# A decoder trunk step: expert weights in 2 MB loads, part of the down projection in fp32, expert visits in another order

## The chip, the cores and the metric

The kernel runs on one core of a Trainium2 chip. The metric is the device time of one execution in microseconds (us). PE is the matrix engine, ACT the scalar, DVE the vector engine, POOL GpSimd; SP only issues transfers.

## The reference

Two layers of a hybrid decoder trunk for 256 prompt rows and 8 sample rows (264 rows of 1024). Each layer is a mixer (input projection, three branches: pooling, convolution, linear recurrence; merged by gates; output projection) and an FFN: dense SwiGLU in layer 0, experts in layer 1. The expert part is what the change touches:

```python
logits = (xt @ router).astype(jnp.float32)
top_vals, top_idx = lax.top_k(logits, TOP_K)          # 2 of 8
gates = jax.nn.softmax(top_vals, axis=-1)
...
for e in range(N_EXPERTS):
    y_e = swiglu(xt, w_gate[e], w_up[e], w_down[e])   # (silu(x @ g) * (x @ u)) @ d
    y = y + combine[:, e:e + 1] * y_e.astype(jnp.float32)
```

Gate and up are 1024 x 3584, down 3584 x 1024, all fp32: 42 MiB an expert, 336 MiB for eight. All arithmetic is fp32.

## The kernel before, in words

**Products in fp16 parts.** Every weight is split: ACT writes the high part (`w_hi`, fp16, scaled by 64), DVE the rest (`w_lo = 64 w - w_hi`, L2274 and L2277). Activations are split too. PE sums three fp16 products (`mm3`, L859 to L861). Two input pieces of each mixer (`AS_LANDED`) go to PE in fp32 as they lie, in one matmul per tile (L972).

**Pieces and slots.** The unit is a piece of 1 MiB: 128 partitions x 2048 fp32. Six slots hold the split pieces. At step m of a visit ACT makes the high half of piece m + 6, which waits until PE has used piece m (the slot), and DVE makes its low half right after.

**The expert stage.** The experts are visited one after the other, ordered by their number of tokens (`PLACES`, `CAP_OF`): a visit has `CAPS[v]` slots, 64 to 128. If an expert has more tokens, a further round follows; in the profiled run there is one round of eight visits. A visit has 42 pieces. The hidden width is 7 chunks of 512, in blocks of 2, 2, 2 and 1 chunks. For each block come its gate pieces, its up pieces, then the down pieces of the block before. A gate or up piece of a block of two chunks holds two tiles of 128 input rows by 1024 columns, that of the last block four by 512; a down piece holds 256 rows of 1024. Between blocks ACT takes the silu of gate, DVE multiplies by up (L2292), and both split the product (L1686, L2312). PE also gathers the next visit's tokens by a one-hot product (ahead of the last two down pieces), and adds the last visit's outputs back (`scatter`, added to `z` by DVE, L2268).

**Loads.** SP issues all of them in order (L646): one of 1 MiB per piece, into 14 homes in turn (`RING = 14`): the six stage slots and eight stretches of SBUF that the mixers no longer need. The load of piece n waits until the low half of piece n - 14 is made (`lo_done`). In the first visit `new_home` names what each home waits for.

**The turn from mixer to experts.** The first six expert pieces are split during the second mixer's last steps. ACT's program has the first expert piece (L1350) just ahead of the eight splits of the merged branches (L1565); DVE makes the low part of each (L1926), and PE's output projection needs them. Then come norm, routing (top 2, ranks, sorting of experts) and the first gather.

## Time and profile before

| | |
|---|---|
| median of 3 runs | 1504.56 us (1502.7 to 1506.28) |
| profiled execution, first to last instruction | 1504.0 us |
| PE busy | 1418.1 us (94%) |
| DVE busy | 1331.8 us (89%) |
| ACT busy | 1107.7 us (74%) |
| moved from HBM | 460.79 MB, 308 GB/s over the span |

The page cuts the span into 40 equal slices of 37.6 us. The expert loads run from slice 16 to the end of slice 39. Busy times of PE are modelled from pipelined matmuls and are high; starts are exact, so the step from one matmul to the next is the better measure of one.

### The profile page before, as it was taken

What the parts mean: (1) busy time and instruction counts of PE and PEld (TensorE: products, weight loads), DVE (VectorE), ACT (ScalarE), POOL (GpSimd) and SP (SyncE); (2) the same over time, 40 slices, a digit from 0 to 9 for tenths busy, and PEclk for the clock granted to TensorE, in tenths of its full rate; (3) what the DMA queues carried; (4) which work ended last, traced back from release to release, by engine and by line L of the source; (5) the groups of instructions that cost most, each with busy time, mean ns of one, the idle gap of its engine ahead of it and who ended that gap; (6) DMA issues with size and microseconds to landing.
All of it is one profiled execution on the core that took longest, in us unless ns stands there. A gap on an engine that the chain in (4) does not pass through costs nothing.

```text
span 1504.0 us, 40039 instructions
## 1 busy us (share of the span) xinstructions
PE 1418.1 (94%) x17659; PEld 1161.2 (77%) x17659; DVE 1331.8 (89%) x1324; ACT 1107.7 (74%) x1036; POOL 111.0 (7%) x160
## 2 busy tenths in 40 slices
...
GB/s 316 237 168 155 162 235 219 141 183 236 171 180 141 172 87 270 345 304 380 405 413 392 412 411 397 411 409 394 411 407 410 412 406 411 411 401 410 411 396 132
DMA packets 141347, 464.86 MB, mean 309 GB/s; under 512 B 8234, under 2 KB 10410, under 8 KB 126800
## 3 DMA queue, kind: packets, MB, share of 16 engines
...
q8 instruction: 141, 2.31, 0.6%
...
HBM read 460.79 MB, written 2.89 MB: 308 GB/s over the span
## 4 chain that ended last, share of the span: by engine, by line
PE 56%; DVE 29%; DMA 5%; issue 4%; ACT 3%; POOL 1%; SPq 1%; DVEq 0%; ACTq 0%
PE ps L859 17%; PE ps L860 17%; PE ps L861 17%; DVE w_lo L2274 13%; DVE w_lo L2277 6%; ACT w_hi L1655 2%; PE ps L972 2%; DMA x<-in_moe_w_gate 2%; DMA stage<-in_w_in 2%; DMA stage<-in_moe_w_up 1%; DVE w_lo L1746 1%; POOL x L786 1%; DVE arena L2292 1%; DVE arena L2312 1%; SPq L646 1%
## 5 line engine op out<-in xcount | busy, mean ns | idle before, releaser
L861 PE MATMUL ps<-arena,w_lo 128*128 128x128 f16 (+7 forms) x3952 | 568.9, 215 | 13.7 <-issue 13.6
L859 PE MATMUL ps<-arena,w_hi 128*128 128x128 f16 (+7 forms) x3952 | 569.1, 215 | 13.4 <-issue 6.6
L860 PE MATMUL ps<-arena,w_hi 128*128 128x128 f16 (+7 forms) x3952 | 569.1, 215 | 11.3 <-issue 11.3
L859 PEld LDWEIGHTS ps<-arena,w_hi 128*128 128x128 f16 x3952 | 388.3, 100 | 28.9 <-issue 16.9
L860 PEld LDWEIGHTS ps<-arena,w_hi 128*128 128x128 f16 x3952 | 388.2, 100 | 25.1 <-issue 16.5
L861 PEld LDWEIGHTS ps<-arena,w_lo 128*128 128x128 f16 x3952 | 388.2, 100 | 12.8 <-issue 6.9
L859 PE MATMUL ps<-xhl,w_hi 128*128 128x264 f16 x1120 | 312.0, 279 | 11.8 <-DVE w_lo L1746 4.6
L860 PE MATMUL ps<-xhl,w_hi 128*128 128x264 f16 x1120 | 311.9, 278 | 0.0
L861 PE MATMUL ps<-xhl,w_lo 128*128 128x264 f16 x1120 | 311.8, 278 | 0.0
L1746 DVE SCALAR_TENSOR_TENSOR w_lo<-stage,w_hi 128x2048 f16<-128x2048 f32 (+1 forms) x95 | 210.5, 2236 | 81.7 <-ACT w_hi L1352 81.4
L1352 ACT ACTIVATE w_hi<-stage 128x2048 f16<-128x2048 f32 (+1 forms) x95 | 174.5, 1853 | 88.1 <-PE ps L861 75.3
L2274 DVE SCALAR_TENSOR_TENSOR w_lo<-stage,w_hi 128x2048 f16<-128x2048 f32 x84 | 190.5, 2282 | 4.2 <-ACT w_hi L1655 4.0
L1655 ACT ACTIVATE w_hi<-stage 128x2048 f16<-128x2048 f32 x84 | 173.9, 2099 | 14.8 <-PE ps L861 10.5
L859 PE MATMUL ps<-w_hi,arena 128*128 128x512 f16 (+6 forms) x448 | 172.4, 385 | 8.3 <-DVE arena L2312 7.4
L860 PE MATMUL ps<-w_lo,arena 128*128 128x512 f16 (+6 forms) x448 | 171.8, 383 | 0.0
L861 PE MATMUL ps<-w_hi,arena 128*128 128x512 f16 (+6 forms) x448 | 171.4, 383 | 0.0
L2274 DVE SCALAR_TENSOR_TENSOR w_lo<-mixer_only,w_hi 128x2048 f16<-128x2048 f32 x63 | 142.6, 2282 | 10.6 <-ACT w_hi L1655 10.6
L1655 ACT ACTIVATE w_hi<-mixer_only 128x2048 f16<-128x2048 f32 x63 | 130.4, 2093 | 10.7 <-PE ps L861 7.0
L859 PEld LDWEIGHTS ps<-xhl,w_hi 128*128 128x128 f16 x1120 | 110.4, 99 | 33.2 <-DVE w_lo L1746 4.7
L2277 DVE SCALAR_TENSOR_TENSOR w_lo<-stage,w_hi 128x2048 f16<-128x2048 f32 x56 | 126.5, 2282 | 1.9 <-ACT w_hi L1657 1.7
L860 PEld LDWEIGHTS ps<-xhl,w_hi 128*128 128x128 f16 x1120 | 110.4, 99 | 18.1
L861 PEld LDWEIGHTS ps<-xhl,w_lo 128*128 128x128 f16 x1120 | 110.5, 99 | 17.4
(345 smaller groups left out, 1937.1 us busy)
## 6 DMA issues: line engine op xcount, KB each, us to landing
stage<-in_moe_w_up SPq DMA_DIRECT2D x57, 1024.0 KB, 14.0
stage<-in_moe_w_down SPq DMA_DIRECT2D x56, 1024.0 KB, 14.4
stage<-in_w_in SPq DMA_DIRECT2D x43, 1024.0 KB, 5.5
mixer_only<-in_moe_w_up SPq DMA_DIRECT2D x39, 1024.0 KB, 13.1
stage<-in_moe_w_gate SPq DMA_DIRECT2D x33, 1024.0 KB, 8.4
arena<-in_moe_w_gate SPq DMA_DIRECT2D x32, 1024.0 KB, 13.4
mixer_only<-in_moe_w_gate SPq DMA_DIRECT2D x24, 1024.0 KB, 13.7
x<-in_moe_w_down SPq DMA_DIRECT2D x16, 1024.0 KB, 14.8
```

The costliest lines, as they stand in the source:

```text
L646: sp.dma_start(dst, src).then_inc(landed(n)[0], 16)
L786: nc.gpsimd.tensor_scalar(x[:, j, :], z[:, j, :], 1.0, vec_d(g, l, j), ALU.mult, ALU.add).then_inc(S["x_pool"], 1)
L859: mm(out, ah, bh, start=start, stop=False, skip_group_check=True)
L860: mm(out, ah, bl, start=False, stop=False, skip_group_check=True)
L861: return mm(out, al, bh, start=False, stop=stop, skip_group_check=True)
L972: t = mm(bank(names_[j])[:, 0:T], home(piece)[:, k * width + j * P:k * width + (j + 1) * P], x[:, kk, :], start=(kk == 0), stop=(kk == KT ...
L1352: fn(w_hi[:, n % SLOTS, 0:tiles * width], home(n)[:, 0:tiles * width], ACT.Copy, scale=WS).then_inc(S["hi_done"], 1)
L1655: fn(paired(w_hi, n), as_loaded(n), ACT.Copy, scale=WS).then_inc(S["hi_done"], 1)
L1746: V.scalar_tensor_tensor(w_lo[:, sl, 0:tiles * width], home(n)[:, 0:tiles * width], WS, w_hi[:, sl, 0:tiles * width], ALU.mult, ALU.subtra ...
L2274: V.scalar_tensor_tensor(paired(w_lo, n), as_loaded(n), WS, paired(w_hi, n), ALU.mult, ALU.subtract).then_inc(S["lo_done"], 1)
L2277: V.scalar_tensor_tensor(w_lo[:, n % SLOTS, :], home(n), WS, w_hi[:, n % SLOTS, :], ALU.mult, ALU.subtract).then_inc(S["lo_done"], 1)
L2292: V.scalar_tensor_tensor(h_e[:, 0:len(cs), 0:4 * cap], ps[:, 2:2 + len(cs), 0:4 * cap], 1 / WS, silu_e[:, 0:len(cs), 0:4 * cap], ALU.mult, ...
```

## The change

Three things, which need each other in the code.

1. **Loads.** A load is 2 MiB or 1.5 MiB, 23 a visit instead of 42 (`LOADS`), into seven homes of 2 MiB. Gate and up are cut by columns into a side of 2048 (blocks 0 and 1) and one of 1536 (blocks 2 and 3); a load holds 256 input rows of a side. A down load holds one chunk, 512 rows. A piece stays 1 MiB and takes its part out of one or two loads (`halves_of`); so the order of the pieces changes too, blocks 0 and 1 taking turns. A home is filled again when the last piece that reads it is done (`LAST_OF`). ACT splits a piece with one instruction per load; DVE with one per tile of rows, so two or four of 1024 or 512 elements instead of one of 2048.
2. **fp32 down.** In visits 1, 3 and 6 the last six pieces, the down pieces of blocks 2 and 3, aren't split: PE multiplies them in fp32 out of their homes with the fp32 product.
   The steps that handle the hidden chunks have fixed places: DVE's products (`hidden`) at steps 13, 15, 33 and 35 of a visit, each waiting for PE's last up piece of the block, its low parts (`hidden_lo`) at 14, 16, 34 and 36 (the last two not in the fp32 visits), its additions to `z` at 9 and 13; ACT's silus at 5, 7, 20 and 30. The gather for the next visit comes after piece 35 instead of piece 39.
3. **Order of visits.** Slots by visit were 128, 88, 128, 104, 96, 80, 72, 64 and become 128, 64, 104, 96, 80, 128, 72, 88.

```diff
-RING = 14
-TWICE = 5
-RING_ORDER = list(range(TWICE, 12)) + list(range(TWICE)) + [12, 13]
+BIG = 2 * PIECE
+HOMES_AFTER = [2, 3, 4, 0, 1, 5, 6]
...
-PLACES = [0, 4, 1, 2, 3, 5, 6, 7]
+PLACES = [0, 7, 2, 3, 5, 1, 6, 4]
...
+SIDE = [2048, D_EX - 2048]
 def visit_order():
-    order = []
-    for b in range(NB):
-        order += [(kind, b, q) for kind in "gu" for q in range(n_pieces(b))]
-        if b:
-            order += [("d", b - 1, q) for q in range(n_pieces(b - 1))]
-    return order + [("d", NB - 1, q) for q in range(n_pieces(NB - 1))]
-VISIT = len(visit_order())
-ROUND = NE * VISIT
-assert VISIT % SLOTS == 0 and ROUND % RING == 0
+    def in_turn(kind, b):
+        return [(kind, i, q) for part in range(2) for i in (b, b + 1)
+                for q in range(part * n_pieces(i) // 2, (part + 1) * n_pieces(i) // 2)]
+    def whole(kind, *blocks):
+        return [(kind, i, q) for i in blocks for q in range(n_pieces(i))]
+    return (in_turn("g", 0) + in_turn("u", 0) + in_turn("g", 2) + whole("d", 0, 1) + whole("u", 2, 3)
+            + whole("d", 2, 3))
+ORDER = visit_order()
+VISIT = len(ORDER)
+LOADS = ([("g", 0, q) for q in range(4)] + [("u", 0, q) for q in range(4)] + [("g", 1, q) for q in range(4)]
+         + [("d", 0, c) for c in range(4)] + [("u", 1, q) for q in range(4)] + [("d", 0, c) for c in range(4, NC)])
+NLOADS = len(LOADS)
+def loads_of(m):
+    kind, b, q = ORDER[m]
+    if kind == "d":
+        return [LOADS.index(("d", 0, BLOCKS[b][q // 2]))]
+    per = 4 // n_pieces(b)
+    return [LOADS.index((kind, b // 2, per * q + i)) for i in range(per)]
+LAST_OF = [max(m for m in range(VISIT) if j in loads_of(m)) for j in range(NLOADS)]
+FP32_DOWN = (1, 3, 6)
+FP32_FROM = ORDER.index(("d", 2, 0))
+assert FP32_FROM % SLOTS == 0 and VISIT % SLOTS == 0
+NSPLIT = [FP32_FROM if v in FP32_DOWN else VISIT for v in range(NE)]
+HSPLIT = [2 if v in FP32_DOWN else NB for v in range(NE)]
...
+GU_BANKS = {("g", 0): (0, 1), ("u", 0): (0, 1), ("g", 1): (2, 3), ("u", 1): (2, 3), ("g", 2): (0, 1), ("u", 2): (0, 1),
+            ("g", 3): (2,), ("u", 3): (3,)}
+GU_FILL = {("g", 0): 0, ("u", 0): 1, ("g", 1): 0, ("u", 1): 1, ("g", 2): 2, ("u", 2): 3, ("g", 3): 2, ("u", 3): 2}
+GU_READ = {("g", 0): (0, 0), ("u", 0): (0, 1), ("g", 1): (2, 0), ("u", 1): (2, 1), ("g", 2): (0, 2), ("u", 2): (0, 3),
+           ("g", 3): (2, 2), ("u", 3): (3, 0)}
+LO_BANK = (2, 1)
...
-        HOMES = [stage[:, (PRE + i) % SLOTS, :] for i in range(SLOTS)] + [
-            mixer_only[:, 0:PIECE], mixer_only[:, PIECE:2 * PIECE], landing[:, 0, :], landing[:, 1, :],
-            xhl.rearrange("p i k t -> p (i k t)").bitcast(F32)[:, 0:PIECE], scratch[:, 0:PIECE],
-            x.rearrange("p k t -> p (k t)")[:, 0:PIECE], mixer_only[:, 2 * PIECE:]]
-        assert len(HOMES) == RING
+        landing = carve([BIG])
+        HOMES = [stage[:, (PRE + i) % SLOTS:(PRE + i) % SLOTS + 2, :].rearrange("p i c -> p (i c)") for i in (0, 2, 4)] + [
+            mixer_only[:, 0:BIG], landing, mixer_xhl[:, BIG:2 * BIG], zx[:, 0:BIG]]
...
+        def home_of(i, first):
+            return i if first and i < 2 else HOMES_AFTER[(i - 2) % len(HOMES)]
...
+        def halves_of(at, m, to, both=False):
+            kind, b, q = order[m]
+            slot = to[:, (PRE + m) % SLOTS, :]
+            if kind == "d":
+                return [(load_home(at, loads_of(m)[0])[:, (q % 2) * PIECE:(q % 2 + 1) * PIECE], slot)]
+            width = 512 * len(BLOCKS[b])
+            c0, side = (BLOCKS[b][0] * 512) % 2048, SIDE[b // 2]
+            k = KT // n_pieces(b)
+            dst = slot.rearrange("p (two k c) -> p two k c", two=2, k=k)
+            if both:
+                return [(load_home(at, j)[:, 0:2 * side].rearrange("p (k n) -> p k n", k=2)[:, :, c0:c0 + width]
+                         .rearrange("p k (c two) -> p two k c", two=2), dst[:, :, 2 * i:2 * i + 2, :])
+                        for i, j in enumerate(loads_of(m))]
+            return [(load_home(at, j)[:, t * side + c0:t * side + c0 + width].rearrange("p (c two) -> p two c", two=2),
+                     dst[:, :, 2 * i + t, :]) for i, j in enumerate(loads_of(m)) for t in range(2)]
...
+        def load_src(e, j):
+            kind, side, q = LOADS[j]
             if kind == "d":
-                return (A["moe_w_down"][0, e, f + q * 256:f + q * 256 + 256, :]
-                        .rearrange("a (p k) n -> (a p) k n", p=P)), 2, D
+                return (A["moe_w_down"][0, e, q * 512:q * 512 + 512, :]
+                        .rearrange("a (q p k) n -> (a p) q (k n)", p=P, k=2)), PIECE
             w = A["moe_w_gate"] if kind == "g" else A["moe_w_up"]
-            width = 512 * len(BLOCKS[b])
-            k = KT // n_pieces(b)
-            return (w[0, e, q * k * P:(q + 1) * k * P, f:f + width]
-                    .rearrange("a (k p) n -> (a p) k n", p=P)), k, width
-        def split_at(at, q, behind):
-            m = q - behind
-            last = max(i for i, p in enumerate(order) if p[0] == "u")
-            if at[1] == NE - 1 and m in (last - 2, last):
-                m = last if m == last - 2 else -1
-            return order[m] if m >= 0 else ("", 0, 0)
+            return (w[0, e, q * 2 * P:(q + 1) * 2 * P, side * 2048:side * 2048 + SIDE[side]]
+                    .rearrange("a (k p) n -> (a p) k n", p=P)), SIDE[side]
...
+                    for j in range(NLOADS):
+                        i = v * NLOADS + j
+                        if first and i < 9:
+                            new_home(i)
+                        elif i < 7:
+                            sp.wait_ge(*in_visit(bank_full, 5, (r, 0), -1))
                         else:
-                            sp.wait_ge(S["lo_done"], so_far((r, v), VISIT, split(n - RING + 1)))
-                        load(*visit_piece(e, m), n + v * VISIT + (0 if first else ROUND))
-            def new_home(m):
-                if m < SLOTS:
-                    sp.wait_ge(S["lo_done"], split(PRE + m - SLOTS + 1))
-                elif m == SLOTS:
+                            was = ((r, (i - 7) // NLOADS), (i - 7) % NLOADS)
+                            load_used(*was)
+                        src, width = load_src(e, j)
+                        sp.dma_start(load_home((r, v), j)[:, 0:2 * width].rearrange("p (k n) -> p k n", k=2), src
+                                     ).then_inc(load_landed((r, v), j)[0], 16)
+            def load_used(at, j):
+                m = LAST_OF[j]
+                if m < NSPLIT[at[1]]:
+                    sp.wait_ge(S["lo_done"], split_so_far(at, m + 1))
+                else:
+                    sp.wait_ge(*piece_used(at, m))
+            def new_home(i):
+                if i < 3:
+                    sp.wait_ge(S["lo_done"], split(PRE + 2 * i + 2 - SLOTS))
+                elif i == 3:
                     filled(sp, ("so", L - 1))
-                elif m == 9:
+                elif i == 4:
                     sp.wait_ge(S["out_dma"], 16 * 11 * L)
-                elif m == 10:
+                elif i in (5, 6):
+                    load_used((0, 0), i - 5)
+                elif i == 7:
                     filled(sp, ("mix", L - 1, 15, 3))
-                elif m == 11:
+                    filled(sp, "logits")
+                elif i == 8:
                     filled(sp, ("msq", 2))
-                elif 12 <= m < 12 + TWICE:
-                    sp.wait_ge(S["lo_done"], split(PRE + m - 12 + 1))
-                elif m == 12 + TWICE:
                     filled(sp, ("xtok", 2, 1))
                     sp.wait_ge(S["z_start"], KT)
-                elif m == 13 + TWICE:
-                    filled(sp, "logits")
-            visits(0, True)
+            visits(0)
...
+                as_landed_ = m >= NSPLIT[at[1]]
+                if as_landed_:
+                    pe.wait_ge(*columns_read("u", blk, at))
+                    pe.wait_ge(*load_landed(at, loads_of(m)[0]))
+                    rows = load_home(at, loads_of(m)[0])[:, (q % 2) * PIECE:(q % 2 + 1) * PIECE]
+                    h = h_fp32[:, 3, :] if blk == 3 else silu_e[:, c % 4, :]
+                else:
+                    pe.wait_ge(S["h_split"], blocks_split(at, blk + 1))
+                    pe.wait_ge(S["lo_done"], split_so_far(at, m + 1))
+                for half in range(2):
+                    b = 4 + half
+                    if blk == 0 and q == 0:
+                        pe.wait_ge(*tokens_added(at, 1))
+                    for k in range(2):
+                        f = 2 * (q % 2) + k
+                        cols = slice(f * cap, (f + 1) * cap)
+                        start, stop = c == 0 and f == 0, c == NC - 1 and f == 3
+                        if as_landed_:
+                            t = mm(ps[0:cap, b, :], h[:, cols], rows[:, k * D + half * 512:k * D + half * 512 + 512],
+                                   start=start, stop=stop, skip_group_check=True)
+                        else:
+                            t = mm3(ps[0:cap, b, :], h_split[:, c % 4, 0, cols], h_split[:, c % 4, 1, cols],
                                     wh(slot, k, half * 512, half * 512 + 512, D),
-                                    wl(slot, k, half * 512, half * 512 + 512, D),
-                                    c == 0 and f == 0, c == NC - 1 and f == 3)
-                        if end:
-                            t.then_inc(bank_full[b], 1)
-                    if not end:
-                        t.then_inc(S["part_used"], 1)
-            def up_to_gather(at, first=False):
+                                    wl(slot, k, half * 512, half * 512 + 512, D), start, stop)
+                    if end:
+                        t.then_inc(bank_full[b], 1)
+                if not end:
+                    t.then_inc(S["part_used"], 1)
...
+            def hi_of(at, m):
+                parts = halves_of(at, m, w_hi, True)
+                for src, dst in parts[:-1]:
+                    fn(dst, src, ACT.Copy, scale=WS)
+                src, dst = parts[-1]
+                fn(dst, src, ACT.Copy, scale=WS).then_inc(S["hi_done"], 1)
...
+            def lo_of(at, m):
+                parts = list(zip(halves_of(at, m, w_lo), halves_of(at, m, w_hi)))
+                for (src, dst), (_, hi) in parts[:-1]:
+                    V.scalar_tensor_tensor(dst, src, WS, hi, ALU.mult, ALU.subtract)
+                (src, dst), (_, hi) = parts[-1]
+                V.scalar_tensor_tensor(dst, src, WS, hi, ALU.mult, ALU.subtract).then_inc(S["lo_done"], 1)
```

## Rows read from the trace of the kernel before

**Rows 1.** Page: rate of the core in the 40 slices; chain by engine.

```profile
GB/s 316 237 168 155 162 235 219 141 183 236 171 180 141 172 87 270 345 304 380 405 413 392 412 411 397 411 409 394 411 407 410 412 406 411 411 401 410 411 396 132
...
PE 56%; DVE 29%; DMA 5%; issue 4%; ACT 3%; POOL 1%; SPq 1%; DVEq 0%; ACTq 0%
```

**Rows 2.** Timeline of the SP queue (start, length, what), visits 1 and 7.

```profile
708.99 5.66 SPq L646 DMA_DIRECT2D stage<-in_moe_w_gate  x3
...
1455.42 0.99 SPq L646 DMA_DIRECT2D stage<-in_moe_w_down  x2
```

**Rows 3.** DMA view, two short windows: the issue there; the last number is us to landing.

```profile
stage<-in_moe_w_gate SPq DMA_DIRECT2D x1, 1024.0 KB, 5.1
...
stage<-in_moe_w_down SPq DMA_DIRECT2D x1, 1024.0 KB, 21.1
```

**Rows 4.** Timeline of ACT: first splits of three visits; two splits of the last.

```profile
736.04 2.09 ACT L1655 ACTIVATE w_hi<-stage 128x2048 f16<-128x2048 f32 x1 [0.68 <-PE ps L861]
...
838.77 2.07 ACT L1655 ACTIVATE w_hi<-stage 128x2048 f16<-128x2048 f32 x1
...
953.40 2.10 ACT L1655 ACTIVATE w_hi<-stage 128x2048 f16<-128x2048 f32 x1 [0.68 <-PE ps L861]
...
1472.11 1.91 ACT L1657 ACTIVATE w_hi<-zsq 128x2048 f16<-128x2048 f32 x1 [0.57 <-DMA zsq<-in_moe_w_down]
...
1477.15 1.91 ACT L1657 ACTIVATE w_hi<-stage 128x2048 f16<-128x2048 f32 x1
```

**Rows 5.** Windows of three visits: length, busy us (instructions) by engine, PEclk, DMA share, GB/s.

```profile
824.30:934.10 109.80, 108.08 (x1558) 91.93 (x1557) 104.93 (x62) 92.10 (x56) 0.00 (x0) 1.00 1.02 406
1152.20:1261.70 109.50, 98.45 (x1680) 78.08 (x1677) 108.94 (x65) 94.39 (x61) 0.00 (x0) 0.98 1.02 409
1371.10:1477.10 106.00, 89.29 (x1598) 69.00 (x1597) 101.21 (x62) 89.22 (x56) 0.00 (x0) 0.92 1.00 397
```

**Rows 6.** DMA view of stretches with 8 KB, 4 KB and 2 KB rows, in that order.

```profile
DMA packets 468, 3.12 MB, mean 416 GB/s; under 512 B 47, under 2 KB 47, under 8 KB 130
...
q1 hardware_dynamic: 467, 3.10, 100.2%
...
DMA packets 4065, 15.87 MB, mean 408 GB/s; under 512 B 240, under 2 KB 240, under 8 KB 4022
...
q1 hardware_dynamic: 4062, 15.82, 101.8%
...
DMA packets 1885, 4.22 MB, mean 395 GB/s; under 512 B 64, under 2 KB 64, under 8 KB 1806
```

**Rows 7.** Timeline of DVE, first visit: low halves of pieces 6, 7 and of piece 34.

```profile
646.55 4.47 DVE L2274 SCALAR_TENSOR_TENSOR w_lo<-mixer_only,w_hi 128x2048 f16<-128x2048 f32 x2
...
718.11 2.28 DVE L2274 SCALAR_TENSOR_TENSOR w_lo<-mixer_only,w_hi 128x2048 f16<-128x2048 f32 x1
```

**Rows 8.** Timelines of DVE, then of ACT, end of the second mixer.

```profile
573.51 8.89 DVE L1746 SCALAR_TENSOR_TENSOR w_lo<-stage,w_hi 128x2048 f16<-128x2048 f32 x4
...
584.02 0.42 DVE L1926 TENSOR_TENSOR xhl<-zsq,xhl 128x264 f16<-128x264 f32 x1
...
581.55 2.10 ACT L1350 ACTIVATE w_hi<-stage 128x2048 f16<-128x2048 f32 x1 [0.21 <-PE ps L861]
583.54 0.41 ACT L1565 ACTIVATE xhl<-zsq 128x264 f16<-128x264 f32 x1
```

**Rows 9.** DVE groups by form, expert stage (busy us, mean ns).

```profile
L2312 DVE TENSOR_TENSOR arena<-arena 128x1024 f16<-128x1024 f32 x6 | 7.3, 1217 | 0.0
...
L2312 DVE TENSOR_TENSOR arena<-arena 128x512 f16<-128x512 f32 x5 | 3.4, 685 | 0.0
```

**Rows 10.** Timeline of PE: fp32 matmuls of 264 columns; two fp16 ones of 512.

```profile
152.41 7.95 PE L972 MATMUL ps<-x,stage 128*128 128x264 f32 x35
...
1429.92 0.38 PE L859 MATMUL ps<-w_hi,arena 128*64 128x512 f16 x1
1430.13 0.38 PE L860 MATMUL ps<-w_lo,arena 128*64 128x512 f16 x1
```

447 lines of the change are left out of this document (236 added, 211 removed).

## The prediction

> **What bounds the kernel now.** The page came first: from slice 18 on the core moves 380 to 413 GB/s in every slice until the last [rows 1]. That is the stage of the eight experts. Each visit to an expert loads 42 MiB (1 MiB = 1024 KB), and the slices hardly differ although the visits have 64 to 128 slots. The chain in the same rows names PE and DVE, not DMA, so I checked it against the loads. The queue's timeline and the landing view give two loads: the first of the second visit is issued at 708.99 and lands 5.1 later, at 714.1; the very last is the second of the pair that starts at 1455.42, issued at 1456.0, and lands 21.1 later, at 1477.1 [rows 2, 3]. After the first of them 293 loads land: 763.0 / 293 = 2.604 us per MiB, 109.4 us per visit. A load alone takes 5.1 us, and at the end one takes 21 us, so many stand in the queue: DMA never rests. The windows of the visits say the same: a DMA share of 1.02 in a visit where PE works 108 of 109.8 us (128 slots) and in one where DVE works 108.9 of 109.5 (80 slots) [rows 5]. The ACT timeline shows who waits. The second visit's first split starts at 736.04, 22 us after its load landed; in the last visit the splits start as the loads land, and the last starts at 1477.15 [rows 4]. So the engines are slightly quicker than the loads (22 us of reserve gone over six visits, so about 109.4 - 3.7 = 105.7 us each), and the end is set by when the stream of loads starts to run without a break, by its rate, and by the 27 us from the last landing to the end.
>
> **The change, term by term.** All of it is summed against the profiled execution: 1504.0 us from first to last instruction, 0.6 below the median of the runs, 1504.56.
>
> *Rate of the loads.* Gate and up loads of 1024 columns read rows of 4 KB (24 MiB a visit), those of 512 columns 2 KB (4 MiB), down loads 8 KB (14 MiB). After, 30 MiB have rows of 8 KB and 12 MiB (the narrow side, 1536 columns) of 6 KB. The price of a row comes in two ways [rows 6]. From the rates: 416 GB/s with 8 KB rows, 408 with 4 KB, 395 with 2 KB, so 2.521, 2.570 and 2.655 us per MiB. The mix of before would be 2.562 and that of after 2.526 (6 KB put between, 2.537); raised by measured over mix (2.604 / 2.562), after is 2.567, a saving of 0.037. From the packets: 38.9 us with a share of 101.8% on 16 engines is 634 us; less about 40 rows of 8 KB, over 3782 rows of 4 KB, it is 0.164 us each. In the same way 7.5 us at 100.2% give 0.316 for 8 KB. That is 0.011 fixed plus 0.152 per 4 KB, so 0.087 for 2 KB and 0.240 for 6 KB, and the mix is 2.605 before (measured: 2.604) and 2.537 after: a saving of 0.068. Over the 294 MiB from the second visit on this is -11 to -20 us. I take **-17**, nearer to the way that gives 2.604 back.
>
> *Start of the unbroken stream.* Two steps. First, the end of the mixer. The first load is now 2 MiB and needs two stage slots. They are free after the second of four DVE splits that start at 573.51 and take 2.2 each, at 578.0 [rows 8]. A load alone took 5.1, of which 2.5 is its own MiB, so 2 MiB land at 578.0 + 2.6 + 5.1 = 585.7. ACT would split it at 581.55 and has the merge's fp16 parts queued behind it (L1565, first at 583.54); DVE needs them at 584.02 and is busy with the merge and the splits from there on [rows 8]. So ACT, DVE, and PE behind them, come about **4.2** later, and so does the expert stage. Zero is the other end, if ACT catches up. Second, the homes. Loads 16 to 19 of a visit (up, narrow side) keep four of seven homes until piece 34, the first to need two of them. The next visit's first load waits for it. In the first visit the low half of that piece is made at 718.11 and takes 2.28 [rows 7]; shifted by 4.2 and with its four smaller instructions it is done at 724.8, and data flows at 727.4, where before it flowed at 714.1 - 2.6 = 711.5. In both kernels 42 MiB are in by then. Loads 20 to 22 were issued by 711, so the queue runs dry for some 5 us before that. The stream starts **15.9** later; the bounds are 10 and 18.
>
> *Later waits for that home.* Once loads are the bound, the queue still holds load 22's tail when load 16's home comes free. Load 19 to load 22 are three loads of 5.06; less 2.6 for the start of a transfer and about 7.4 from load 19's landing to the low half of piece 34, the engines may lag 5 us behind the data before DMA rests. In the second visit they lag about 7 (PE still works off the 128 slots of the first), in the others less: the down pieces are split in 2.2 us, under the 2.54 per MiB. **+2**, bounds 0 and 7.
>
> *DVE.* The low half of a gate or up piece is two instructions of 1024, or four of 512. One of 2048 takes 2.28 and four in a row 8.89, so they step by 2.20 and 0.08 of each overlaps [rows 7, 8]. Those of 1024 and 512 take 1.217 and 0.685 [rows 9]: two of 1024 cost 2 x 1.137 - 2.20 = 0.07 more, four of 512 cost 4 x 0.605 - 2.20 = 0.22 more. With 24 and 4 pieces that is 2.5 us a visit. Three visits save 6 x 2.20 = 13.2. Without overlap the four and the two would cost 0.46 and 0.15, so 5.4 a visit. The cover is the loads' 42 x 2.54 = 106.7 against the engines' 105.7; a visit without fp32 comes to about 106, level with them. The page "VectorE: DVE Perf Modes" of the Trainium skill (The TRN2 errata) speaks against this edit: an operation reading SBUF pays a fixed term of some 150 cycles. As an estimate from that page the edit would cost 5.6 a visit, DVE would bound five visits by 2 us each, and the sum would be 10 higher; the 8.89 for four shows half of that term hidden.
>
> *PE.* An fp32 matmul of 264 columns stands as two records that step by 0.22 (35 take 7.95), so 0.87 for 512 columns, where three fp16 matmuls take 0.65, three steps of 0.21 to 0.22 [rows 10]. 24 of them a visit add 5.3 us. With 128 slots a visit takes 114.6 us, first split to first split [rows 4], and PE is busy through all of it; its 7 x 4 x 2 x 8 x 3 = 1344 gate and up matmuls step with their columns at 2.4 GHz (clock granted 1.00 there), so 96 slots take 17.9 less, 96.7, and 64 and 72 still less. They run while ACT and DVE split the next visit's first six pieces. **0.** A visit of 128 slots is 8 longer than its loads; after it comes a light one, which makes the lag good, so moving the places is **0** as well.
>
> *Tail.* The last two pieces now land together, so the last low half is one ACT split later: 1.9. DVE's own lag in the last visit adds about 1. **+3**, bounds 1 and 7.
>
> Sum: -17 + 15.9 + 2 + 3 = +3.9, so 1507.9 in the span and **1508** as a run.
>
> **Rivals.**
> *Faster: the wide rows give more than the start takes.* Every row of 8 KB at its stretch's 416 GB/s and 6 KB close to it is 2.525 us per MiB: 294 x 0.079 = -23. With the mixer's 4.2 absorbed the start costs 11.7, the later waits nothing, the tail 2: -9, and toward 1494 if the homes come free sooner too. For it: 2.605 from the packets is so near to the measured 2.604. Against it: even 8 KB stretches held stalls in their average. The page "DMA: Bandwidth & Descriptors" (Measured) has 425 GB/s for 16 MB and 341 for 1 MB; by it alone, as an estimate, 2.467 per MiB and 1486. But the trace runs its 1 MiB loads at 408 back to back, so load size as such is already covered.
> *Slower: the four held homes stop the queue in every visit.* If the engines lag more than 5 us behind load 19 each time, DMA rests for the excess: 2 us in seven visits is +14, so 1522. It decides from a lag of 5; the 106 against 106.7 is its best argument, the light visits speak against it.
> *The rows do not get quicker.* If 6 KB is moved as 4 KB and 2 KB, a row is 0.251 and not 0.240, 1.4 us a visit: 1518.
>
> **How the numbers follow.** Forecast 0.42 (own range 1501 to 1514), faster rival 0.36, held homes 0.17, rows no quicker 0.05. 0.2% is 3 us, about what a measurement here can tell from no change. The forecast's range holds 0.18 within it and 0.24 above, the faster rival 0.34 below and 0.02 within, the others are above but for their edge. So faster 0.35, same 0.20, slower 0.45. The range 1488 to 1523 takes in both rivals and the ends of rate and start.
>
> **What would show it.** Rate right: in the middle visits 42 MiB take 106 to 107.5 us, above 410 GB/s. Start right: the second visit's first load issued near 725, with DMA idle just before; the mixer's last stage some 4 us later. Homes: each visit's first load issued while load 22 still moves. Tail: 27 us becomes 30. It is wrong if ACT in the last visit waits for PE and not for loads, if the first expert load of the second visit is issued before 718, or if a MiB takes under 2.51 or over 2.58.

## The result and the profile after

| | before | changed |
|---|---|---|
| median of the runs made together | 1504.9 us | 1535.24 us (1533.34 to 1535.71) |
| ratio | | 1.0196, interval 1.0182 to 1.0211 |
| profiled execution | 1504.0 us | 1531.4 us |
| packets, mean rate over the span | 141347, 309 GB/s | 106145, 304 GB/s |

The change costs 30 us; I had forecast 3.4 us and a range up to 1523. First the page of the changed kernel: its rates, then the chain by engine. They answer [rows 1].

```profile
GB/s 316 230 163 152 191 199 242 138 195 219 138 232 129 147 138 252 234 292 383 367 418 389 420 417 404 419 418 404 416 417 413 418 398 365 418 419 388 418 395 30
...
PE 57%; DVE 32%; ACT 4%; DMA 3%; issue 3%; POOL 1%; SPq 1%; DVEq 0%; ACTq 0%
```

From slice 18 on there are slices of 417 to 420 GB/s, more than any of before; but others fall to 365 and 367, and the last has 30 where before had 132. The loads are quicker and rest more. In the chain DVE has 32% (before 29%) and DMA 3% (before 5%).

The visits tell more. I mark each by the instruction with which ACT takes up the rows of the visit before (L1719, before L1633): it waits for that visit's last down sum, so the marks cut PE's work. Windows of the changed kernel between these marks, then of the kernel before (length, busy us and instructions of PE, PE's loads, DVE, ACT, POOL; PEclk, DMA share, GB/s):

```profile
core 0: us, PE busy (x) PEld busy (x) DVE busy (x) ACT busy (x) POOL busy (x), PEclk, DMA share, GB/s
644.60:763.30 118.70, 118.50 (x1648) 98.13 (x1646) 111.22 (x124) 94.68 (x62) 0.00 (x0) 0.98 0.83 328
763.30:865.70 102.40, 87.42 (x1483) 62.03 (x1480) 91.34 (x91) 76.90 (x54) 0.00 (x0) 0.95 0.99 408
865.70:976.40 110.70, 106.98 (x1641) 89.35 (x1640) 105.26 (x97) 92.70 (x61) 0.00 (x0) 1.00 1.00 413
976.40:1081.50 105.10, 100.97 (x1505) 79.34 (x1503) 93.59 (x92) 78.11 (x53) 0.00 (x0) 0.98 1.00 413
1081.50:1189.80 108.30, 96.62 (x1627) 77.08 (x1626) 103.01 (x96) 90.59 (x60) 0.00 (x0) 0.98 1.01 415
1189.80:1305.30 115.50, 115.32 (x1617) 94.95 (x1615) 109.28 (x98) 93.87 (x62) 0.00 (x0) 1.00 0.96 394
1305.30:1407.50 102.20, 89.85 (x1489) 65.74 (x1486) 90.76 (x90) 77.08 (x54) 0.00 (x0) 0.97 0.99 407
1407.50:1513.00 105.50, 97.04 (x1566) 78.61 (x1565) 93.90 (x87) 76.64 (x50) 0.00 (x0) 1.00 0.81 331
```

```profile
639.90:752.90 113.00, 113.00 (x1553) 92.17 (x1551) 108.32 (x89) 93.91 (x58) 0.00 (x0) 1.00 0.93 365
752.90:856.70 103.80, 97.77 (x1602) 79.57 (x1600) 102.50 (x61) 88.88 (x57) 0.00 (x0) 1.00 1.02 405
856.70:970.60 113.90, 113.90 (x1563) 93.67 (x1560) 106.98 (x62) 93.90 (x58) 0.00 (x0) 1.00 1.02 407
970.60:1074.90 104.30, 103.94 (x1627) 88.42 (x1624) 103.46 (x61) 89.75 (x57) 0.00 (x0) 1.00 1.02 404
1074.90:1178.80 103.90, 98.67 (x1598) 81.57 (x1595) 103.34 (x62) 88.90 (x57) 0.00 (x0) 1.00 1.02 409
1178.80:1281.70 102.90, 91.89 (x1596) 72.40 (x1594) 102.49 (x62) 87.85 (x58) 0.00 (x0) 0.98 1.02 410
1281.70:1385.80 104.10, 90.01 (x1579) 69.51 (x1577) 102.48 (x62) 89.05 (x57) 0.00 (x0) 0.95 1.02 407
1385.80:1485.60 99.80, 85.69 (x1466) 65.33 (x1463) 92.15 (x57) 77.43 (x48) 0.00 (x0) 0.93 0.91 364
```

Before, the expert stage starts at 639.9 and its marks end at 1485.6; after, at 644.6 and 1513.0; from the last mark to the end both take 18.4. So of the 27.4 us between the two profiles 4.7 arise ahead of the experts, 5.7 in the first visit (118.7 against 113.0) and 17 in the seven others (749.7 against 732.7).

In the rows of before, DVE works 102.5 of 103.8 us, 103.34 of 103.9, 102.49 of 102.9. These visits were held by DVE, those of 128 slots by PE; in that of 104 slots both are full (PE 103.94, DVE 103.46 of 104.3). The rows also say how the loads stood to this. Length times rate gives 257.6 MB for the second to the seventh visit, where six visits use 252 MiB, 264.2 MB. So the loads, without rest, were the slower stream, and lived on the reserve with which they had started. In the rows after, the three fp32 visits (the second, fourth and seventh) have only 91 to 94 us of DVE work, and still last 102.4, 105.1 and 102.2.

Two steps of my stream can be read off directly. SP's timeline, and the landing view for the issue at 1473.43 (last number: us to landing):

```profile
730.58 0.39 SPq L732 DMA_DIRECT2D stage<-in_moe_w_gate  x1
...
1473.43 0.37 SPq L732 DMA_DIRECT2D zx<-in_moe_w_down  x1
```

```profile
zx<-in_moe_w_down SPq DMA_DIRECT2D x1, 2048.0 KB, 17.9
```

The second visit's first load is issued at 730.58 (I had 724.8). The last load lands at 1473.43 + 17.9 = 1491.3, 40 us before the end, where before had 27 [rows 3]. DVE's last low half, after and before:

```profile
1500.98 2.28 DVE L1850 SCALAR_TENSOR_TENSOR w_lo<-zx,w_hi 128x2048 f16<-128x2048 f32 x1
```

```profile
1479.18 2.28 DVE L2277 SCALAR_TENSOR_TENSOR w_lo<-stage,w_hi 128x2048 f16<-128x2048 f32 x1
```

It ends 12 us after the last landing, before 4.4 after its own. The engines trail the data at the end.

### The profile page after: what moved, and what is told of

Same layout as the page of the kernel before. It is cut to its first block, busy times and chain, and to the rows that moved or that the text cites. A ratio compares the mean times of both kernels' runs of the same rounds, so it can differ in the third digit from the quotient of the medians.

```text
span 1531.4 us, 39741 instructions
## 1 busy us (share of the span) xinstructions
PE 1434.8 (94%) x17587; PEld 1163.1 (76%) x17587; DVE 1308.8 (85%) x1588; ACT 1078.8 (70%) x1044; POOL 108.9 (7%) x160
## 2 busy tenths in 40 slices
DMA packets 106145, 464.83 MB, mean 304 GB/s; under 512 B 5802, under 2 KB 7978, under 8 KB 75216
## 4 chain that ended last, share of the span: by engine, by line
PE 57%; DVE 32%; ACT 4%; DMA 3%; issue 3%; POOL 1%; SPq 1%; DVEq 0%; ACTq 0%
PE ps L924 16%; PE ps L926 16%; PE ps L925 16%; DVE w_lo L1850 13%; DVE w_lo L1848 9%; PE ps L1324 4%; ACT w_hi L1439 2%; PE ps L1037 2%; DMA stage<-in_w_in 2%; DVE w_lo L1841 1%; DVE z L2371 1%; DVE arena L2385 1%; PE ps L1238 1%; POOL zx L851 1%; DVE arena L2395 1%
## 5 line engine op out<-in xcount | busy, mean ns | idle before, releaser
L924 PE MATMUL ps<-mixer_xhl,w_hi 128*128 128x264 f16 x1120 | 312.2, 279 | 15.7 <-DVE w_lo L1841 4.6
L925 PE MATMUL ps<-mixer_xhl,w_hi 128*128 128x264 f16 x1120 | 312.0, 279 | 0.0
L926 PE MATMUL ps<-mixer_xhl,w_lo 128*128 128x264 f16 x1120 | 312.0, 279 | 0.0
L1439 ACT ACTIVATE w_hi<-stage 128x2048 f16<-128x2048 f32 (+1 forms) x137 | 263.2, 1945 | 28.3 <-PE ps L926 17.6
L1430 ACT ACTIVATE w_hi<-stage 128x2048 f16<-128x2048 f32 (+1 forms) x95 | 174.4, 1852 | 89.5 <-PE ps L926 75.6
L1850 DVE SCALAR_TENSOR_TENSOR w_lo<-stage,w_hi 128x1024 f16<-128x1024 f32 (+2 forms) x137 | 198.5, 1461 | 0.7 <-ACT w_hi L1439 0.7
L1439 ACT ACTIVATE w_hi<-mixer_xhl 128x2048 f16<-128x2048 f32 (+1 forms) x91 | 175.9, 1945 | 19.6 <-PE ps L926 13.1
L924 PE MATMUL ps<-w_hi,arena 128*128 128x512 f16 (+6 forms) x376 | 142.7, 379 | 4.6 <-DVE arena L2395 4.6
L1848 DVE SCALAR_TENSOR_TENSOR w_lo<-stage,w_hi 128x1024 f16<-128x1024 f32 (+1 forms) x125 | 129.7, 1050 | 17.7 <-ACT w_hi L1439 17.6
L926 PE MATMUL ps<-w_hi,arena 128*128 128x512 f16 (+6 forms) x376 | 142.5, 379 | 0.0
L924 PEld LDWEIGHTS ps<-mixer_xhl,w_hi 128*128 128x128 f16 x1120 | 110.6, 99 | 36.5 <-DVE w_lo L1841 4.7
L1850 DVE SCALAR_TENSOR_TENSOR w_lo<-mixer_xhl,w_hi 128x1024 f16<-128x1024 f32 (+2 forms) x91 | 135.1, 1495 | 0.8 <-ACT w_hi L1439 0.8
L925 PEld LDWEIGHTS ps<-mixer_xhl,w_hi 128*128 128x128 f16 x1120 | 110.6, 99 | 18.1
L926 PEld LDWEIGHTS ps<-mixer_xhl,w_lo 128*128 128x128 f16 x1120 | 110.6, 99 | 17.5
```

The lines of the kernel that those rows point to most:

```text
L924: mm(out, ah, bh, start=start, stop=False, skip_group_check=True)
L925: mm(out, ah, bl, start=False, stop=False, skip_group_check=True)
L926: return mm(out, al, bh, start=False, stop=stop, skip_group_check=True)
L1430: fn(w_hi[:, n % SLOTS, 0:tiles * width], home(n)[:, 0:tiles * width], ACT.Copy, scale=WS).then_inc(S["hi_done"], 1)
L1439: fn(dst, src, ACT.Copy, scale=WS).then_inc(S["hi_done"], 1)
L1848: V.scalar_tensor_tensor(dst, src, WS, hi, ALU.mult, ALU.subtract)
```

## The experiments

All times are medians; "against before" is the ratio to the kernel before on the same chip. The kernel before took 1503.6 to 1505.3 us there, so a difference between two runs is good to 1 or 2 us; where it matters I give it as well with each run taken against its own kernel before.

### Are the loads still in the sum?

**Half of each load left out**, in the visits behind the first, in both kernels.

```diff
+                        if v:
+                            src, dst = src[:, 0:1], dst[:, 0:1]
```

> The changed kernel, in which every load of the visits behind the first brings only half of its rows' columns (one of the two tiles), so DMA has half the work; the sums of those visits use old data in the other half. Theory (the experts are bound by the engines, loads at 2.49 us per MiB have room): not under 1522, against 1535. Rival (the gaps in the stream of loads set the end): under 1505.

Measured: 1533.24 us (1.0192 against before), 2 us less than the changed kernel.

> The kernel before with half of each load left out in the visits behind the first, in the same way. Theory (before, loads and engines were level, with 22 us of reserve gone by the last visit): 1485 to 1500, and this time says what the engines of before alone take: the difference to the changed kernel's same run is what the engines' side of the change costs, 25 to 45 us. Rival (before was bound by the loads alone): under 1480.

Measured: 1496.91 us (0.9953). Both theories hold. Before, all the time that quicker loads could ever give back was 7.5 us; its first six visits keep their lengths to 0.1 us, and only the last two get shorter (104.1 to 102.2, 99.8 to 94.0). (Its profiled run also begins the experts 4.5 us sooner, with nothing changed ahead of them; the marks of single profiles scatter by that much.) So the reserve lasted until the last two visits. Without the loads' pace the change costs 1533.2 - 1496.9 = 36 us; the waits for held homes are still in it.

**The order of the visits alone**, in the kernel before: `PLACES = [0, 7, 2, 3, 5, 1, 6, 4]`.

> The kernel before with the places of the changed one ([0, 7, 2, 3, 5, 1, 6, 4]) and nothing else. Theory (the order alone is worth nothing: the two visits of 128 slots take 113 to 114 us wherever they stand, the others 103 to 104, and only the last one differs): 1502 to 1509. Rival (a late visit of 128 slots costs, since loads can't make it good any more): 1510 to 1515.

Measured: 1504.20 us, ratio 1.0002 (0.9992 to 1.0011). The order is worth nothing. The opposite edit, the old places in the changed kernel, puts an fp32 visit on 104 slots:

> The changed kernel with the places of before ([0, 4, 1, 2, 3, 5, 6, 7]), fp32 visits still second, fourth and seventh, so those of 88, 104 and 72 slots. Theory (the order of the visits is worth nothing by itself; the fp32 visit of 104 slots has 107 + 6 us of PE work and costs some 7 us more than one of 96): 1533 to 1545. Rival (the mixing of full and light visits is what costs, because a visit of 128 slots stands late at 115 us): under 1525.

Measured: 1542.91 us, 7.7 more than the changed kernel and in the theory's range. The marks put it elsewhere, though: the fp32 visit of 104 slots takes 107.2 us, 2.1 more than that of 96, and the visit of 128 slots, now right behind an fp32 visit, 119.8 where it took 115.5.

### The two starts

The first expert piece waits for the first 2 MiB load. ACT's timeline in the changed kernel:

```profile
584.53 2.04 ACT L1439 ACTIVATE w_hi<-stage 128x2048 f16<-128x2048 f32 x1 [4.65 <-DMA stage<-in_moe_w_gate]
```

The merge's parts (L1651) stand behind these 4.65 us. In the first experiment ACT takes this piece after them:

```diff
+                    late = l == L - 1 and s == 13
-                    if not start:
+                    if not start and not late:
                         hi(b0 + 2 * s + 1 + AHEAD)
...
+                        if late:
+                            hi(b0 + 2 * s + 1 + AHEAD)
```

> The changed kernel, in which ACT takes the high half of the first expert piece, the only one that waits for the first 2 MB load at the mixer's end, after the merge's fp16 parts instead of ahead of them. Theory (that wait of 4.65 us delays the merge by 4 to 5 us, PE rests about 3 us at 580 to 590, and the granted clock of 0.6 to 0.7 in 635 to 650 costs the first visit another 5 to 6): -8 to -11 against the changed kernel, 1524 to 1527, with a clock of 1.00 from 635 on. Rival (the clock falls for another reason, the idle time between the mixer and the experts): -4, 1531. Third: ACT catches up anyway, 1535.

Measured: 1529.49 us, so 5.7 less. The first mark is back at 639.8 (in the eight profiles of kernels with this wait it stands at 643.0 to 646.9, in the twelve without it at 635.4 to 640.3), but the first visit still takes 117.3. Between the two theories, so something else held that visit. The timeline of this run at the first expert matmul shows it:

```profile
637.79 0.16 DVE L2292 TENSOR_SCALAR count<-ps 128x8 f32<-128x8 f32 x1
...
638.16 0.26 PE L924 MATMUL ps<-arena,w_hi 128*128 128x128 f16 x1 [3.35 <-DVE w_lo L1853]
```

PE rests 3.35 us. The view names DVE's low half, but what ends at 637.95 is the instruction behind it, which reads the experts' counts out of bank 2 (L2292); the changed kernel's PE waits for that bank ahead of its first gate piece, the one before didn't. The wait is needed in later visits only. Taken out of the first, with the edit above kept:

```diff
+                        first = isinstance(at[0], int) and at == (0, 0)
-                        for b in (0, 1, 2, 6):
+                        for b in (0, 1, 6) if first else (0, 1, 2, 6):
```

> The changed kernel with ACT's first expert piece behind the merge (as in the run of the mixer's end, 1529.5) and, new, without TensorE's wait for bank 2 ahead of the first gate piece of the first visit (that bank holds the experts' counts, which DVE reads only after the low half of the sixth piece; the first gate fills banks 0 and 1). Theory (this wait is what moves the first expert matmul from 634.8 to 638.2 and lowers the clock behind it): first matmul at 635, granted clock 1.00 from 635 to 650, first visit 113 to 115 us instead of 117.3, in all 1524.5 to 1527. Rival (the wait is covered, since the first visit is held by the loads or by DVE at 111 us of work): 1529.5, first visit still 117.

Measured: 1526.29 us (1.0142), 8.9 less than the changed kernel; the first visit takes 113.5. Windows with the granted clock (third number from the right; the first behind the length is PE's busy time), the changed kernel and then this run:

```profile
585.00:595.00 10.00, 6.03 (x39) 4.31 (x37) 8.09 (x19) 4.31 (x8) 0.00 (x0) 0.83 0.43 176
635.00:640.00 5.00, 4.55 (x48) 4.14 (x48) 3.93 (x7) 1.19 (x2) 0.00 (x0) 0.66 0.99 360
640.00:645.00 5.00, 2.04 (x20) 2.08 (x21) 4.67 (x14) 0.44 (x1) 0.00 (x0) 0.70 0.18 72
645.00:650.00 5.00, 5.00 (x60) 5.00 (x58) 4.41 (x30) 2.49 (x3) 0.00 (x0) 0.62 0.00 0
```

```profile
585.00:595.00 10.00, 10.00 (x92) 8.73 (x89) 9.85 (x18) 5.33 (x8) 2.43 (x5) 1.00 0.50 198
635.00:640.00 5.00, 5.00 (x93) 5.00 (x91) 4.31 (x12) 0.13 (x1) 0.00 (x0) 1.00 0.15 60
640.00:645.00 5.00, 5.00 (x94) 5.00 (x92) 4.46 (x27) 4.66 (x4) 0.00 (x0) 1.00 0.01 3
645.00:650.00 5.00, 5.00 (x93) 5.00 (x91) 4.90 (x10) 5.00 (x4) 0.00 (x0) 1.00 0.00 0
```

In the stretch of PE's first rest (6.03 us busy of 10 at 585 to 595) the granted clock is 0.83, around the second (2.04 of 5 at 640 to 645) it is 0.66, 0.70 and 0.62 of full speed: stretches partly at 1.2 and partly at 2.4 GHz. Without the two waits these stretches have 1.00; with the first alone mended, 635 to 645 had 0.76 and 0.89. But the 0.66 comes ahead of the wait for bank 2: the clock falls already during the ranks and the gather, where PE works little. The run without both waits still has this fall, in the windows 630 to 636 (0.85, 0.50 and 0.80 in steps of 2 us, behind 0.68 us of work in the 2 us before); the kernel before has 1.00 there. Why isn't shown. What the second edit takes away is the rest and the fall behind it. So a wait of 3.35 us cost 3.8 us of the first visit in the profiles, clock and all, and 3.2 in the medians.

### DVE's small instructions

The kernel before with two instructions of 1024 columns for each low half of a gate or up piece:

```diff
-V.scalar_tensor_tensor(paired(w_lo, n), as_loaded(n), WS, paired(w_hi, n), ...)
+V.scalar_tensor_tensor(paired(w_lo, n)[:, :, 0:H], as_loaded(n)[:, :, 0:H], WS, ...)
+V.scalar_tensor_tensor(paired(w_lo, n)[:, :, H:], as_loaded(n)[:, :, H:], WS, ...)
```

> The kernel before, with the low half of each gate and up piece of the experts made by two DVE instructions of 1024 columns instead of one of 2048. Nothing else is changed. By the pitches (1.135 against 2.202 / 2 each) that is 0.07 us for each of 28 pieces, 2 us of DVE a visit. Theory (DVE at 102.5 of 104 us bounds the ordinary visits of before as much as the loads do): +8 to +14, 1513 to 1519. Rival (loads at 2.604 us per MiB cover it, as my sum had it): 1503 to 1507.

Measured: 1511.60 us, +7.2 (1.003 to 1.0064). Just under the theory's 8, and not hidden. The four DVE-bound visits between the second and the sixth grow by 1.5 to 1.7 us each, those of 128 slots by nothing, and the last two, where the loads were late, by nothing either (103.9 against 104.1, 98.5 against 99.8).

The other way round, the changed kernel with one low half a piece. The split keeps the columns as they lie, and PE's weight loads pick every second one:

```diff
-            o = (j % 2) * (PIECE // 2) + k * (width // 2) + P * (2 * i + j // 2)
-            return t[:, slot, o:o + P]
+            o = k * width + 2 * P * (2 * i + j // 2) + j % 2
+            return t[:, slot, o:o + 2 * P - 1:2]
```

> The changed kernel with both starts mended (the run of both starts, 1526.3), and the gate and up pieces split as they lie: their columns are no longer sorted into even and odd ones by the split, PE's weight loads read every second column instead. So the low half of a piece of 1024 columns is one DVE instruction of 2048, and of the narrow ones two. Theory (DVE's smaller instructions cost 2.3 us in each visit bound by DVE, five of them): -8 to -13, 1513 to 1518. Rival (weight loads at a stride of two fp16 elements are slower than those in a row, and PE pays for it): over 1530, most in the visits of 128 slots.

Measured: 1511.73 us (1.006), 14.6 less than the run of both starts, more than I expected (13.8 with each against its own kernel before); in the profiles 12 of it lie in the visits and 3 ahead of them. The DVE groups of the expert stage, this run and the changed kernel (busy us, mean ns, idle before):

```profile
L1850 DVE SCALAR_TENSOR_TENSOR w_lo<-stage,w_hi 128x2048 f16<-128x2048 f32 x118 | 266.6, 2283 | 16.0 <-ACT w_hi L1436 15.9
```

```profile
L1848 DVE SCALAR_TENSOR_TENSOR w_lo<-stage,w_hi 128x1024 f16<-128x1024 f32 x80 | 97.6, 1220 | 17.3 <-ACT w_hi L1439 17.3
L1850 DVE SCALAR_TENSOR_TENSOR w_lo<-stage,w_hi 128x1024 f16<-128x1024 f32 x80 | 97.5, 1219 | 0.0
```

One instruction takes 2283 ns where two take 1220 and 1219 (they overlap by 0.08, so 2.27 as a pair against 2.20). The second visit of 128 slots, where PE is the bound, takes 115.1 against 115.5: the stride in the weight loads costs PE nothing. But the edit does a second thing, which I had not named: ACT now reads its source in a row too. Its splits of 2048 out of the stage homes take 1.905 us in the mean where they took 2.036, and over the eight visits ACT works 643.2 us instead of 680.7, DVE 781.5 instead of 798.5. The kernel before shows the same two prices, 2.10 for a gate or up piece and 1.91 for a down piece. No run changes DVE's instructions alone in the changed kernel, so ACT's part in the 14.6 is open; that DVE's part is real is shown by the run before this one.

### What an fp32 visit gives back

```diff
-FP32_DOWN = (1, 3, 6)
+FP32_DOWN = ()
```

> The changed kernel with no fp32 down pieces (FP32_DOWN = ()); wide loads, places and all else as changed. Changed kernel: 1535. Theory (the three fp32 visits save DVE 13 us of splits each and hand it back as idle time: they take 102 to 105 us with only 91 us of DVE work, as ACT stands behind PE's gather and fp32 matmuls): without them these three visits take 105 to 107 us, the visits behind them lose their bubble of 3 to 5 us, and the time is 1528 to 1540. Rival (the fp32 visits do give their 13 us each, and the loss lies elsewhere): 1560 to 1574.

Measured: 1540.92 us, 5.7 more than the changed kernel. Three times 13.2 us of DVE work are worth 5.7. The visits take 107.9, 110.1 and 106.0 instead of 102.4, 105.1 and 102.2, but the ones behind them 107.6, 106.6 and 103.8 instead of 110.7, 108.3 and 105.6. With one low half a piece and both starts mended it is the same:

> The same kernel with one low half a piece, both starts mended, and no fp32 down pieces: wide loads and new places alone remain of the change. Theory (fp32 is worth 5 to 6 us as before, in the run without it): 4 to 8 above the same kernel with fp32, so 1517 to 1526. Rival (with DVE lighter, the ordinary visits come to 104 us and the fp32 visits with their tail save nothing): equal to it or below, 1508 to 1515.

Measured: 1516.82 us, 5.1 more than with fp32.

The end of an fp32 visit in the changed kernel, ACT's timeline (in brackets the idle time before and what ended it) and SP's:

```profile
835.03 0.42 ACT L1748 ACTIVATE arena<-ps 128x256 f32<-128x256 f32 x1
843.35 0.52 ACT L1710 ACTIVATE arena<-ps 128x416 f16<-128x416 f32 x1 [7.89 <-PE ps L1238]
...
847.48 2.03 ACT L1439 ACTIVATE w_hi<-arena 128x2048 f16<-128x2048 f32 x1 [0.37 <-DMA arena<-in_moe_w_gate]
852.45 2.04 ACT L1439 ACTIVATE w_hi<-stage 128x2048 f16<-128x2048 f32 x1 [2.94 <-DMA stage<-in_moe_w_gate]
854.40 2.07 ACT L1439 ACTIVATE w_hi<-arena 128x2048 f16<-128x2048 f32 x1
856.38 4.02 ACT L1439 ACTIVATE w_hi<-stage 128x2048 f16<-128x2048 f32 x2
862.38 2.07 ACT L1439 ACTIVATE w_hi<-mixer_xhl 128x2048 f16<-128x2048 f32 x1 [1.98 <-DMA mixer_xhl<-in_moe_w_gate]
865.68 0.68 ACT L1719 ACTIVATE arena<-ps,gate_slot 64x512 f16<-64x512 f32 x1 [1.22 <-PE ps L1324]
```

```profile
838.80 0.38 SPq L732 DMA_DIRECT2D arena<-in_moe_w_gate  x1
839.40 2.19 SPq L732 DMA_DIRECT2D stage<-in_moe_w_gate  x2
842.09 0.37 SPq L732 DMA_DIRECT2D mixer_xhl<-in_moe_w_gate  x1
```

ACT is done with piece 35 and the silu at 835.4 and waits 7.89 for PE's gather, which comes after PE's piece 35. Then come the next visit's first six splits. They need its loads 0 to 3, and these four were issued only at 838.80 to 842.09, when piece 34 and 35 gave the homes of loads 16 to 19 free. They land about 5 us apart: the first split starts at 847.48, the second at 852.45 and the sixth at 862.38, each as its load lands (the others need loads that are there). At 864.45 the sixth is done, and the first half of the fp32 sums (24 x 0.87 = 21 us of PE behind the gather) is there only 1.22 us later, at the mark. Four experiments take these waits away one by one and together. Half of the fp32 matmuls left out:

```diff
-                    for k in range(2):
+                    for k in (1,) if as_landed_ else range(2):
```

> The changed kernel, in which each fp32 down piece does only one of its two tiles: 12 fp32 matmuls a visit instead of 24, so PE has 10.4 us behind the gather instead of 20.8; the other tile's sums are left out of the result. DVE and ACT do the same work. Theory (the fp32 tail on PE, serial behind the last split piece and the gather, is what an fp32 visit gives back: DVE has only 13 us of splits to do beside it): each of the three fp32 visits with the visit behind it gets 5 to 8 us shorter, 1512 to 1521 against 1535. Rival (the fp32 visits are held by ACT's and DVE's own order and the tail is covered, as my sum had it): not under 1532.

Measured: 1526.66 us, 8.6 less (7.3 with each against its own kernel before): between the two, so the tail is a part of it. The three fp32 visits themselves get only 0.7 to 1.1 us shorter: ACT's waits for the loads stay (0.4, 2.9 and 1.9 us in the second visit), and now the sixth split, done at 862.7, sets the mark. The tokens read three pieces later:

```diff
+                    if m == (36 if split_all else 39) and v < NE - 1:
+                        next_tokens(at)
```

> The changed kernel, in which ACT reads the next visit's gathered tokens after it has split three pieces of the next visit, in the fp32 visits alone; before, it waits for PE's gather 8 to 10 us ahead of the first of them. Theory (this wait holds ACT and behind it DVE): each fp32 visit or the one behind it gets 4 to 8 us shorter, 1512 to 1523. Rival (the fp32 visits are held by the serial tail of PE, piece 35, gather, 21 us of fp32 matmuls and then the rows, which stays): not under 1531.

Measured: 1536.63 us, no gain. ACT now waits for a load in the place of the gather (waits of ACT in the second visit: total, times, longest):

```profile
ACT w_hi L1439 <- DMA arena<-in_moe_w_gate: 12.6, 1, 12.6
```

> The changed kernel with half of the fp32 matmuls left out (1526.7 by itself) and ACT's read of the gathered tokens behind three pieces of the next visit in the fp32 visits (1536.6 by itself). Theory (an fp32 visit is held twice at its end, by ACT's wait for the gather and by the fp32 matmuls, and each covers the other): together they give more than the 8.6 us of the first alone, 12 to 18 us, 1517 to 1523. Rival (the wait for the gather has nothing to do with it; what is left of the 13 us of splits is lost inside the visit, where DVE waits 5 us for PE's up sums): 1525 to 1529.

Measured: 1530.58 us, outside both ranges and 3.9 more than with half of the fp32 matmuls alone. The theory falls, and the rival's reason isn't it either: ACT's wait for the next visit's first load stands in that visit with 12.2 us.

> The same kernel, and half of each load left out in the visits behind the first. Theory (what is left is the pace of the loads: ACT waits 3 us for the first load of the next visit in each fp32 visit, 42 MiB take 104.6 us): another 5 to 10 us less, under 1515. Rival (engines alone): within 3 us of the kernel with full loads.

Measured: 1510.34 us, 20 less by loads alone, where the same edit gave 2 to the changed kernel. Its second and third visit:

```profile
762.30:858.40 96.10, 81.92 (x1535) 62.21 (x1532) 89.53 (x89) 76.23 (x54) 0.00 (x0) 0.95 0.61 213
858.40:967.20 108.80, 103.66 (x1565) 87.12 (x1563) 106.86 (x98) 91.38 (x61) 0.00 (x0) 0.98 0.61 218
```

The three fp32 visits take 96.1, 95.9 and 96.3 us now (101.3, 105.1 and 101.6 before the edit). Even so ACT waits 10.6 us in the second visit for the first load, whose issue waits for the home; what came sooner are the three loads behind it. With half the loads alone, the run of 1533.24, ACT waited 6.5 us at the same mark for the fp32 sums instead. So an fp32 visit of the changed kernel ends by whichever is last: the four loads behind the held homes or PE's fp32 matmuls, and taking one away shows the other. In the rows above they end 1.2 us apart. The gather in ACT's order ends some 4 us before the first load is there; what it would cost with the other two out of the way was not run.

**More fp32 visits**, on the run of one low half (1511.7): `FP32_DOWN = (1, 3, 4, 6)`, then `(1, 3, 4, 6, 7)`.

> The kernel with one low half a piece and both starts mended (1511.7), with a fourth fp32 visit, the one of 80 slots behind that of 96. Theory (an fp32 visit gives its saving back as a bubble at the start of the next one, and a next visit that is fp32 itself has DVE time to take it up): 1508 to 1511. Rival (each fp32 visit is bound by its own tail on PE, 80 slots have 97 + 5 us of PE work): 1511 to 1516.

> The same with a fifth, the last visit (88 slots), behind which there is nothing to split. Theory (the last visit is held by DVE's 94 us of 104, so 13 us less of splits end it earlier, less the 5 us that fp32 adds on PE): 1500 to 1507, level with the kernel before or faster. Rival (PE's 97 + 5 us bound the last visit as much, since PE starts each piece when it is split and has all fp32 matmuls at the end): 1508 to 1516.

Measured: 1513.49 and 1517.32 us. The rival holds for the fourth; the fifth is 1.3 us above even its rival's range. The fourth fp32 visit takes 106.3 as it did without (106.2), with DVE idle for 18.5 us of it where it was idle for 4.5; the last one takes 106.9 where it took 104.1.

**Homes free sooner**, on the same kernel: the last up pieces in turn, so that loads 16 and 17 are done after piece 32; for it the third block's sums come a step later (in the cut below the products; their fp16 parts move from 34 to 35 as well).

```diff
-... + whole("d", 0, 1) + whole("u", 2, 3) + ...
+... + whole("d", 0, 1) + in_turn("u", 2) + ...
-                    if m == 33:
+                    if m == 34:
                         hidden(at, 2, silu_e, silu_e)
```

> The kernel with one low half a piece and both starts mended (1511.7), with the last six gate and up pieces in turn (two wide, one narrow, two wide, one narrow) instead of four wide and two narrow, so that loads 16 and 17 give their homes free after piece 32 and not 34; the sums of the third block come one piece later for it. Theory (the next visit's loads stand behind the homes held till piece 34, and with ACT's wait for the gather and the fp32 matmuls they hold the fp32 visits): loads come 4 to 5 us sooner at each visit's start, 1504 to 1510. Rival (the wait for the gather covers this as long as it stands where it is): 1510 to 1513.

> The same, and ACT's read of the gathered tokens behind two pieces of the next visit in the fp32 visits. Theory (two of the three things that hold an fp32 visit are eased; the third, 21 us of fp32 matmuls, stays): 1502 to 1508. Rival (ACT then stands in its order before the load of the second piece instead and the tokens come late): 1511 to 1516.

Measured: 1529.49 and 1531.77 us, 18 and 20 more (16 and 18 with each against its own kernel before). The loads did come without a gap (the second visit's first load landed 4.97 us behind the one before it, and 8.5 without the edit), but every visit grew in the first of the two. That of 128 slots went from 115.1 to 117.2, and in it PE waits 1.9 us for DVE's low parts of a block (L2395), which it didn't before: there, one step between the third block's sums and their use is too little. For the other visits this cause isn't shown. The expectation looked at the loads alone. What the held homes cost by themselves isn't separated by this.

### What is left

No version of the changed kernel beats the kernel before; the best, 1511.73, is 0.6% over it. The 30.8 us (1535.2 against 1504.4) are made up so: 8.9 for the two starts, 14.6 for the small low halves (ACT's quicker reading included), and 7.3 for the rest. With each run against its own kernel before it is 8.4, 13.8 and 8.1. That rest is a gain of 5.1 by fp32 and a loss of 12.4 by what stays in the run without it (1516.8): wide loads, homes, and the new order of pieces and sums. Its visits sum to 856.3 us against 846.6 for the kernel before in the same order of visits, most of it in the second (106.3 against 102.2) and fourth (106.8 against 103.9). DVE has the same work in both, 823.8 and 822.4 us; what grows is the time in which it rests. Which edit costs this, of the loads or of the order, was not tried; that a step more or less matters is shown by the run with the sums a step later, no more.

## Why the prediction was wrong, step by step

**What bounds the kernel: the step that failed.** I read a DMA share of 1.02 in every visit as loads that set the pace of the whole stage, with "engines slightly quicker than the loads", so that 17 us of quicker loads counted in full and the engines' added work was covered. The loads were the slower stream, by the rows of before, but their reserve lasted until the last two visits, and their pace was worth 7.5 us in all. Up to there the visits were held by engines, as the same rows [rows 5] say: DVE 108.94 of 109.5 us, PE 108.08 of 109.8. ACT's waits say it most plainly: from the second to the sixth visit of the kernel before none of its splits waits for a load; in the seventh they wait 6.8 us in all, in the eighth 14. So the term of -17 had at most 7.5 to act on, and each term "covered by the loads" had no cover: with half the loads in both kernels the change still costs 36 us. Two of the signs that I had named are there: in the last visit ACT's splits wait 7.4 us for PE, its hidden parts 9.0 for DVE, and nothing for a load; and a MiB takes under 2.51.

**Rate of the loads.** The size was off to the good side: in the rows above the first and the fourth load land at 847.48 and 862.38, three steps of 4.97 us, 2.485 us per MiB, where my price for rows of 8 KB gave 2.528. Loads of 1.5 MiB with rows of 6 KB land 3.76 us apart (918.62 to 933.64 for four steps), so the mix is some 2.49 and not 2.537. The Trainium skill's page "DMA: Bandwidth & Descriptors" (Measured), by whose 425 GB/s I had 2.467 as an estimate, was nearer (4.97 us for 2 MiB is 422 GB/s). It moved little: half the loads gave the changed kernel 2 us.

**Start.** The delay at the mixer's end was right in mechanism and size: 4.2 forecast, 4.65 in the wait, 4.7 in the mark. I missed the wait for bank 2, which stands in the new kernel as one of four banks in a list, and the clock behind both. The start of the stream was late by the cause named, 5.8 us later than said; but in the first visit ACT waits for no load.

**Homes.** "+2" weighed the held homes only against DMA's rest. The wait is ACT's, which has the next visit's first six splits in its order and needs the four held homes for them: 0.4, 2.9 and 2.0 us in the second visit, behind 7.9 for the gather, and 12.6 in one piece with the gather's read moved. What it costs by itself stays open.

**DVE.** 2.5 us a visit was right (pairs of 1.135 against 2.202), the cover was not: +7.2 in the kernel before, -14.6 in the changed one. The estimate from the page "VectorE: DVE Perf Modes" of the Trainium skill (The TRN2 errata), 5.6 a visit and 10 us in all, was too high per instruction, but by it DVE was bound, and so near in sum.

**PE.** The 5.3 us of fp32 were right and their place was wrong: they stand in one block of 20.8 us behind the last split piece, with only 13 us of splits to do beside them. "0" was 7 to 9 us for half of them.

**Places.** 0, and measured 0 in the kernel before. In the changed one the places also say which visits are fp32, and the old ones cost 7.7.

**Tail.** +3 forecast, +13 measured (40 against 27). 7.6 of it are DVE's, which no longer waits for loads and has fallen behind them (12.0 against 4.4). The other 5.6 lie behind DVE's last low half: PE has two down pieces left then, some 49 matmuls of 0.215 us, where before it had one (23).
